# A two-layer decoder step: the inputs of two out-projection stages loaded in the stages before them, and a new order inside one

**Trace summary.** One profiled execution on the slowest core, in us unless ns is written; L12 is line 12 of the kernel. 1 busy time (PEld: TensorE's weight loads), 2 busy tenths in 40 slices (PEclk: granted clock), 3 DMA queues, 4 the chain that ended last, 5 costly groups with the idle time before them and its releaser, 6 DMA issues. The chain is left out here.

```text
span 3273.2 us, 53842 instructions
## 1 busy us (share of the span) xinstructions
PE 2982.2 (91%) x19892; PEld 2614.0 (80%) x19892; DVE 1611.9 (49%) x2528; ACT 1212.3 (37%) x2892; POOL 857.7 (26%) x1223
## 2 busy tenths in 40 slices
PE   7999999889999779989799999999848999995999
PEld 6777899878888667755599999999648999994767
DVE  4562143078888644321455555541037776764251
ACT  5421111189999634322312121211135555552000
POOL 2230000056666511122000000000057766651020
PEclk9999999989999889999799999999959999997999
DMA  4443111173042277798422221222044445435233
GB/s 131 124 140 105 46 40 40 74 168 80 17 91 50 65 229 242 234 315 269 139 79 72 65 78 59 78 79 72 31 109 121 118 120 133 107 94 167 86 119 122
DMA packets 403888, 368.91 MB, mean 113 GB/s; under 512 B 84172, under 2 KB 328081, under 8 KB 398501
## 3 DMA queue, kind: packets, MB, share of 16 engines
q1 hardware_dynamic: 382249, 328.90, 33.9%
q0 software_dynamic: 10240, 33.56, 3.1%
q10 hardware_dynamic: 11168, 3.40, 0.5%
HBM read 251.13 MB, written 114.84 MB: 112 GB/s over the span
## 5 line engine op out<-in xcount | busy, mean ns | idle before, releaser
L1840 PE MATMUL D_ps_y<-D_xT_hi,D_w_hi 128*128 128x416 f32 x1280 | 452.8, 354 | 9.5 <-DVE D_xT_lo L1976 9.5
L1841 PE MATMUL D_ps_y<-D_xT_lo,D_w_hi 128*128 128x416 f32 x1280 | 449.1, 351 | 0.0
L1842 PE MATMUL D_ps_y<-D_xT_hi,D_w_lo 128*128 128x416 f32 x1280 | 448.6, 350 | 0.0
L978 DVE TENSOR_TENSOR_SCAN B_left<-B_ps_z,B_left,B_one 128x512 f32<-128x512 f32 (+3 forms) x272 | 289.7, 1110 | 19.1 <-ACT B_ps_z L939 16.7
L1023 POOL TENSOR_TENSOR B_a<-B_take,B_left 128x512 f32<-128x512 f32 (+3 forms) x272 | 255.8, 958 | 140.6 <-PE B_ps_a L891 82.8
L1840 PEld LDWEIGHTS D_ps_y<-D_xT_hi,D_w_hi 128*128 128x128 f32 x1280 | 240.5, 188 | 12.1 <-issue 9.6
L1842 PEld LDWEIGHTS D_ps_y<-D_xT_hi,D_w_lo 128*128 128x128 f32 x1280 | 240.6, 188 | 3.1
L1841 PEld LDWEIGHTS D_ps_y<-D_xT_lo,D_w_hi 128*128 128x128 f32 x1280 | 241.2, 188 | 2.0
L937 ACT ACTIVATE B_take<-B_ps_z,B_bias 128x512 f32<-128x512 f32 (+3 forms) x320 | 208.5, 652 | 25.5 <-PE B_ps_z L881 18.5
L876 PE MATMUL B_ps_z<-B_qk 128*128 128x128 f32 (+3 forms) x928 | 191.9, 339 | 20.2 <-DVE B_bias L964 19.5
L1640 POOL MEMSET G_ones<- 128x128 f32 x1 | 0.2, 205 | 783.6 <-POOLq L129 783.6
(11 more groups left out here) (404 smaller groups left out, 6876.0 us busy)
## 6 DMA issues: line engine op xcount, KB each, us to landing
scratch_strips<-D_out SPq DMA_DIRECT2D x32, 1040.0 KB, 4.8
scratch_turned<-A_turned SPq DMA_DIRECT2D x64, 256.0 KB, 2.9
C_pg<-in_cache_k POOLq DMA_DIRECT2D x64, 256.0 KB, 4.0
C_pg<-in_cache_k SPq DMA_DIRECT2D x64, 256.0 KB, 3.3
C_pg<-in_cache_v SPq DMA_DIRECT2D x64, 256.0 KB, 4.7
C_pg<-in_cache_v POOLq DMA_DIRECT2D x64, 256.0 KB, 5.3
D_w_raw<-in_w_in_odd SPq DMA_DIRECT2D x32, 512.0 KB, 5.9
B_qk<-scratch_turned SPq DMA_DIRECT2D x30, 384.0 KB, 11.5
```

Of the source, the lines that this page charges most:

```text
L978: dve.tensor_tensor_scan(buf[:, hh, at:at + w][:, ::-1], p_z[n % Z][:, 0:w][:, ::-1], one[:, 0:1].to_broadcast([P, w]), buf[:, hh, at + w: ...
L1840: pe.matmul(dst, w_hi[:, slot, k, :], xT_hi[:, k, cols], start=(k == 0), stop=False)
L1841: pe.matmul(dst, w_hi[:, slot, k, :], xT_lo[:, k, cols], start=False, stop=False)
L1842: mm = pe.matmul(dst, w_lo[:, slot, k, :], xT_hi[:, k, cols], start=False, stop=(k == KC - 1))
```

**Starting point.**

| | us |
|---|---|
| median of 3 runs | 3273.0 |
| profiled execution, its own time | 3274.89 |
| its span, first to last instruction | 3273.2 |
| stage C, 1126.6 to 1578.3 | 451.7 |
| C's first projection matmul | 1175.09 |
| C's key tiles, by the distance of their x_out: without chain steps | 25.6, 27.6, 27.6 |
| the two with the first half's chain steps | 27.4, 29.3 |
| C's value tiles from 1411.4 on | 21.4, 21.3, 20.4, 20.9, 20.2, 18.9 |
| stage F, 2974.2 to 3273.2 | 299.0 |
| mean granted TensorE clock | 0.956 of 2.4 GHz |

**Reference program.**

```python
# layer 0, after the input projection (stage A) and the prompt's attention (stage B)
q, k = rms_norm(q, q_g), rms_norm(k, k_g)
k_all = concat([k_past, k]); v_all = concat([v_past, v])      # 2048 paged keys per sequence
sb = stick_breaking_block(q, k_all, v_all, sb_bias, ...)       # sample group
mix = concat([pool_y, sb]) * silu(gate)
h1 = h + mix @ w_out_even                                      # 1024 -> 1024, then rms_norm
# layer 1, after its input projection (D) and the prompt's delta rule (E)
o, state = gated_delta_rule(q, k, v, g, beta, state)           # sample group in F
y = h1 + (rms_norm(o) * silu(z)) @ w_out_odd
```

**Modification.** Two new classes, Ahead and AheadF, own tiles and semaphores that live across two stages.

- In B, SP loads the page table and C's eleven tables ahead of the store of its third chunk, all eight parts of w_out ahead of the fourth (into C's tiles aT, left, own and xn, which C fills later), and two pages ahead of the fifth; POOL loads two pages at the start of the third head pair.
- C begins with one position. Tiles 0 and 1 are cut in *eighths* (two k-steps), each with a position, so a page group comes twice as often there; later tiles stay at quarters. The split of w_out stands in the first positions.
- The side work of a tile is spread over the quarters: `norm` is parted into `squares` and `norm`; x_out at quarter 0, squares at 1, m_hi at 1 and 2, norm at 2, the gate at 1, residuals at 0 and 2, m_lo of the next tile at 3. SP's stores and loads move with them.
- The sample tile is taken second to last, the last prompt tile last (`tile(t)` swaps the two).
- In E, SP loads F's four src parts, six tables and the first part of w_out_odd at the end of slot 16. In F, w's part 0 has a buffer of its own, and SP begins with o and h1 of tile 0.

What stood in one row between two bank copies is now divided by them. The diff, cut to its core:

```diff
+class Ahead:
...
+        self.aT = sb("aT", [P, self.GROUPS, NPG + 1, P])
+        self.left = sb("left", [P, self.NK + 1])
+        self.own = sb("own", [P, self.GROUPS, W0])
+        self.xn = sb("xn", [P, DM])
+        self.pg_held = sb("pg_held", [P, self.HELD, W0])
...
+        self.loads = [(self.qT2[:, 0, :, :], io["turned"][:, :, 3, NT * P:NT * P + NS]),
+                      (self.qT2[:, 1, :, :], io["turned"][:, :, 0, NT * P:NT * P + NS]),
+                      (self.k_new2[:, 0, :, :], io["turned"][:, :, 1, NT * P:NT * P + NS]),
+                      (self.k_new2[:, 1, :, :], io["turned"][:, :, 2, NT * P:NT * P + NS]),
+                      (self.v_new[:, :], io["v_sample"].rearrange("o b t h d -> (o b t) (h d)")),
+                      (self.bias_h[:, :], io["sb_bias"].rearrange("o h -> h o")),
+                      (self.ident[:, :], const("ident")), (self.row_head[:, :], const("row_head")),
+                      (self.mask_new[:, :], const("mask_new")), (self.own_head[:, :], const("own_head")),
+                      (self.to_token[:, :], const("to_token"))]
...
+    def load_pages(self, eng, io, odd):
+        for n in range(odd, self.HELD, 2):
+            phys = eng.value_load(self.table[0:1, n * NPG:n * NPG + 1], min_val=0, max_val=io["cache_k"].shape[1] - 1)
+            eng.dma_start(self.pg_held[:, n, :], io["cache_k"][0, bass.ds(phys, 1), :, :, :].rearrange(
+                "o p h d -> p (o h d)")).then_inc(self.s_page[n], 16)
+
+    def w_raw(self, k):
+        if k < 4:
+            return self.aT[:, :, :, :].rearrange("p g j i -> p (g j i)")[:, k * DM:(k + 1) * DM]
+        if k < 6:
+            return self.left[:, (k - 4) * DM:(k - 3) * DM]
+        return self.own[:, :, :].rearrange("p g n -> p (g n)") if k == 6 else self.xn[:, :]
...
+                    if half == 2:
+                        sp.dma_start(ahead.table[:, :], io["page_table"].rearrange("b n -> (b n)").unsqueeze(0)).then_inc(
+                            ahead.s_table, 16)
+                        load_all(sp, ahead.s_in, ahead.loads)
+                    if half == 3:
+                        for k in range(KC):
+                            sp.dma_start(ahead.w_raw(k), io["w_out_even"][0, k * P:(k + 1) * P, :]).then_inc(ahead.s_w, 16)
+                    if half == 4:
+                        sp.wait_ge(ahead.s_table, 16)
+                        ahead.load_pages(sp, io, 0)
...
+                if pr == 2 and t == j == hh == 0:
+                    pool.wait_ge(ahead.s_table, 16)
+                    ahead.load_pages(pool, io, 1)
...
+        FINE = 2
+
+        def subs(j):
+            return 2 if j < FINE else 1
+
+        k_at = {p: p for p in range(KG)}
+        v_at = {KG + 1 + n: n for n in range(KG)}
...
+        def tile(t):
+            return {NT - 1: NT, NT: NT - 1}.get(t, t)
...
             load_group(sp, 1, 0)
-            for pos in positions:
-                t = pos // 4
-                if pos < 0:
-                    for k in range(2 * (pos + PRE) + 2, min(KC, 2 * (pos + PRE) + 4)):
-                        load_w(k)
-                    if pos == -PRE:
-                        load_mix(1)
-                    if pos == -1:
-                        for n in range(2):
-                            sp.wait_ge(s_wlo, KC - 1 + n)
-                            load_x(n)
-                if group_after(pos) is not None:
-                    load_group(sp, group_after(pos), 0)
-                if pos >= 0 and pos % 4 == 0 and t + 2 <= NT:
-                    sp.wait_ge(s_mlo, 2 * t + 2)
-                    sp.wait_ge(s_mhi, 2 * t + 1)
-                    load_mix(t + 2)
-                if pos >= 0 and pos % 4 == 3:
-                    store_h1(t)
-                    if t >= 1:
-                        store_xT(t - 1)
-                        if t + 1 <= NT:
-                            next_x(t - 1)
-            store_xT(NT - 1)
+            load_mix(1)
+            load_x(0)
+            load_x(1)
+            next_group(sp, 0, 0)
+            p = 1
+            for j in range(NT - 1):
+                for i in range(4):
+                    for _ in range(subs(j)):
+                        next_group(sp, p, 0)
+                        p += 1
+                    if i == 0:
+                        sp.wait_ge(s_mlo, 2 * j + 2)
+                        sp.wait_ge(s_mhi, 2 * j + 1)
+                        load_mix(j + 2)
+                    if i == 1 and j >= 2:
+                        store_xT(j - 2)
+                    if i == 1 and j >= 1:
+                        store_h1(j - 1)
+                    if i == 3 and j >= 1:
+                        next_x(j - 1)
...
+                    for part in range(subs(j)):
+                        n = KC // 2 // subs(j)
+                        at = KC // 2 * (i % 2) + part * n
+                        project(j, i // 2, range(at, at + n))
+                        sample_work(p)
+                        p += 1
+                    if j == NT - 2 and i == 2:
+                        by_token()
+                if j >= 1:
+                    turn_xn(j - 1)
+            for n in range(2):
+                project(SAMPLE, n, range(KC))
+            turn_xn(SAMPLE - 1)
...
+            def split_w(ks):
+                for k in ks:
+                    act.activation(w_hi[:, k, :], ahead.w_raw(k), ACT.Copy).then_inc(s_whi, 1)
+
+            sample_work(0)
+            act.wait_ge(s_w, 16 * KC)
+            split_w(range(2))
+            m_hi(0, 0)
+            m_hi(0, 1)
+            split_w(range(2, 4))
+            p = 1
+            for j in range(NT - 1):
                 for i in range(4):
-                    sample_work(4 * t + i)
-                if t > 0:
-                    x_out(t - 1)
-                norm(t)
-            m_hi(NT)
-            x_out(NT - 1)
+                    for part in range(subs(j)):
+                        sample_work(p)
+                        if p < 3:
+                            split_w(range(2 * p + 2, 2 * p + 4))
+                        if p == 3:
+                            act.wait_ge(s_wlo, KC)
+                        p += 1
+                    if i == 0 and j >= 2:
+                        x_out(j - 2)
+                    if i == 1 and j >= 1:
+                        squares(j - 1)
+                    if i in (1, 2) and j < NT - 2:
+                        m_hi(j + 1, i - 1)
+                    if i in (2, 3) and j == NT - 2:
+                        m_hi(SAMPLE, i - 2)
+                    if i == 2 and j >= 1:
+                        norm(j - 1)
...
+            def split_w(ks):
+                for k in ks:
+                    dve.wait_ge(s_whi, k + 1)
+                    dve.tensor_tensor(w_lo[:, k, :], ahead.w_raw(k), w_hi[:, k, :].bitcast(F32), ALU.subtract).then_inc(s_wlo, 1)
+
+            sample_work(0)
+            gate_o(0)
+            split_w(range(2))
             m_lo(0)
-            for pos in range(-PRE, 0):
-                sample_work(pos)
-                for k in range(2 * (pos + PRE), 2 * (pos + PRE) + 2):
-                    dve.wait_ge(s_whi, k + 1)
-                    dve.wait_ge(s_w[k % 2], k // 2 * 16 + 16)
-                    dve.tensor_tensor(w_lo[:, k, :], w_raw[:, k % 2, :], w_hi[:, k, :].bitcast(F32),
-                                      ALU.subtract).then_inc(s_wlo, 1)
-            for t in range(NT):
-                if t < NT - 1:
-                    m_lo(t + 1)
+            split_w(range(2, 4))
+            p = 1
+            for j in range(NT - 1):
                 for i in range(4):
-                    sample_work(4 * t + i)
-                    if i == 1:
-                        residual(t, 0)
-                residual(t, 1)
-            dve.wait_ge(s_tok, 1)
-            dve.tensor_copy(o_new[:, :, :], p_z[:, 0:H0 // 2 * NS].rearrange("p (q n) -> p q n", n=NS)).then_inc(s_out, 1)
-            dve.wait_ge(s_out, 1)
+                    for part in range(subs(j)):
+                        sample_work(p)
+                        if p < 3:
+                            split_w(range(2 * p + 2, 2 * p + 4))
+                        p += 1
+                    if i == 0 and j >= 1:
+                        residual(j - 1, 1)
+                    if i == 1 and j < NT - 2:
+                        gate_o(j + 1)
+                    if i == 2:
+                        residual(j, 0)
+                    if i == 2 and j == NT - 2:
+                        dve.wait_ge(s_tok, 1)
+                        dve.tensor_copy(o_new[:, :, :], p_z[:, 0:H0 // 2 * NS].rearrange("p (q n) -> p q n", n=NS)).then_inc(
+                            s_out, 1)
+                        dve.wait_ge(s_out, 1)
+                        gate_o(SAMPLE)
+                    if i == 3:
+                        m_lo(j + 1)
...
+class AheadF:
...
+        self.loads = [(self.src[:, n, :, :], io["strips"][n * H1:(n + 1) * H1, :, SEQ:SEQ + NS].rearrange("h p t -> p h t"))
```

(28 more changed lines are left out.)

392 lines of the change are left out of this document (195 added, 197 removed).

**Predicted.** TensorE's idle time in C and F was what the change could reach. 36 (C) plus 15 (F) less 2.5 (B and E) is 48.5, rounded to 50: 3224.9, or 3223 on the median's footing; likeliest range 3214 to 3232.

**After the run.** Run time went down by 1.7%.

The changed kernel takes 3217.5 us (median of four runs, 3209.1 to 3219.4) against 3273.0: a ratio of 0.9825, 95% interval [0.9808, 0.9843]. Forecast were 3223 and a gain of 50; the gain is 55.5.

| | before | after | gain | forecast |
|---|---|---|---|---|
| start to C's start | 1126.6 | 1130.1 | -3.5 | -1 |
| C | 451.7 | 402.5 | 49.2 | 36 |
| D, G and E | 1395.9 | 1397.1 | -1.2 | -1.5 |
| F | 299.0 | 288.0 | 11.0 | 15 |

What follows compares the result with a forecast made beforehand.

Steps and rivals of the forecast that it cites:

- C's start: Start of C: with early loads in SBUF, VectorE's queue sets the first projection matmul, at 1138 against 1175.1.
- Tiles 0 and 1: First two tiles of C, in eighths: 82 us together, 8.5 of it for splitting and low clock.
- Key tiles 2 to 5: In C: the bank wait and its low clock go, m_lo is 1.2 us late a tile; 105 us.
- First value matmul: In C, one quarter and the second group's last scores behind tile 5: at 1331, against 1378.4.
- Value half: C's tiles with value groups: page traffic sets the pace, so the 159.2 us are kept, to 1490.
- rival 1's half step: C's value half speeds up as stores in SP's queue move: half step 14 us, to 3209; rival's chance 0.18.
- End of C: 39 us to the last projection's end, sample tile's m_lo wait gone, 13.1 behind it; C 36 us less.
- F: Last out-projection: first half tile ends at 2993, before at 3008.5; gain 15.5, taken as 15.
- B and E: Stages that issue the early loads: they pay 1 us in B and 1.5 in E, and gain nothing.
- Rivals 2 (eighths starve): At 259 GB/s, C's tiles 0 and 1 take 105 us instead of 82: 3246; chance 0.12.
- 4 (x late): In C, a residual ahead of m_lo waits for x from HBM: 84 us over 14 tiles, 3307; chance 0.03.
- Rival 3: m_lo's gap costs the clock too in six key tiles of C: 15 us, 3238; chance 0.06.

Runs made afterwards that it cites:

- e6: The changed kernel with VectorE's m_lo(j+1) ahead of the last position's bank copies and scans of tile j: 3193.3 us, ratio 0.9783.
- e4: The changed kernel loading only the first 256 columns of each value page, all engine instructions kept: 3199.9 us.
- e2: The changed kernel with C's tables, page table, raw w_out and four held pages loaded at C's start instead of in B: 3236.0 us.
- e10: The changed kernel with the sample tile at the end of C again, tiles in their own order: 3215.7 us.
- e9: The changed kernel with VectorE's norms of the sample keys in F behind the second half tile's residual instead of ahead of it: 3206.4 us.
- e5: The changed kernel unaltered, run again for comparison on the same chip: 3214.7 us, ratio 0.9834 to the kernel before.

**Why the prediction was right, step by step.**

- **C's start.** Forecast 11 to 12 us to the first projection matmul, measured 11.3. The queue of VectorE summed from the earlier trace rows is what the trace shows, with its microsecond ahead of it (1.10) and the one for a bank (1.21).
- **Tiles 0 and 1.** Forecast 82 us, measured 77.3. 8.5 us for the splitting and the low clock were too many by some 4.5: VectorE's w_lo delayed one bank by 0.33 us, and the waits for m_lo were 1.98 and 1.21 us where 2.1 and 1.2 were forecast. Traffic ran at 261 GB/s, the lower of the two rates, and was enough, since four pages were there already.
- **Key tiles 2 to 5.** Forecast 105, measured 106.5, but the parts differ: 30.1, 27.9, 24.6 and 23.9. m_lo's gap was booked at 1.2 us a tile without a fall of the clock, and 2 more for m_lo behind a scan. It was 0.5 to 0.7 in quiet tiles and 3.67 behind the scan. No wait for a bank was above 0.35, as forecast; that the clock would hold was wrong at tile 3, where it cost 1.3 us (e6, matmuls 144 to 153). The sum came out because these errors cancelled. e6 prices m_lo's place at 11.2 us by matmul 288 (forecast: some 8 for the gaps and 2 behind a scan) and 14.1 by 672, since m_lo's place also cost the value tiles, where nothing had been booked.
- **First value matmul.** 198.0 us behind C's start, forecast 204.4; the difference is the 4.7 of tiles 0 and 1 and 3.1 us in the quarter behind tile 5, less the 1.5 of the key tiles.
- **Value half: the term of the sum that was mis-sized.** "Kept" at 159.2, measured 151.5. The limit was named rightly (e4), but it isn't all of the time. The value groups gave 6.0 us (65.8 to 59.8), as traffic rose from 303 to 323 GB/s, with a DMA share of 0.95 instead of 0.90. A wait of 2.59 us for a scan's result is gone too, and waits for m_lo (1.3) came instead. This is half of rival 1's half step. It belongs to the new order, not to the early loads: with these back in C the value half is as short (150.8 us by its first and last groups, 150.5 after, 158.8 before; e2). That the stores' new places in SP's queue did it was argued and not tried alone.
- **End of C.** Forecast 39 us to the last projection's end and 13.1 behind it; measured 40.7 and 12.2. But e10 shows the wait for m_lo gone with either order: by the rival of e10 the early token sums removed it (they were not moved back alone), and the swap of the tiles costs the tail 1.7 us.
- **C in all.** 402.5 against 415.4 forecast: 6.4 up to the first value matmul, 7.7 in the value half, and -1.7 and 0.9 at the end make up the difference but for rounding. It cancelled in part against F and the late start, so the total came nearer than its terms, and that is luck. The 1.5 us added to the sum of 48.5 had no row behind them.
- **F.** First half tile 19.2 us behind F's start, forecast 19; gain there 15.1, forecast 15. What failed is the assumption that it would stay. At matmul 72 it is 12.2: VectorE's norms of the sample keys, which wait for GpSimd, stand ahead of a residual (e9), a queue that had been hidden by the late start. At the end it is 11.0 in this trace, after a y store whose loads went 5.2 us later (3.7 to 4.3 in the seven others with this F, whose matmul 792 comes at 274.2 to 275.6). So this last loss is for the most part that of one execution, and F's 15 was nearer than 11.0 makes it look.
- **B and E.** Forecast 1 and 1.5. B's length is the same to 0.3 us (e2). E's varies by itself, from 510.4 to 519.3 us over twelve traces, with both sides' values in it, so nothing below that is measurable. The 3.5 us by which C starts late are not the change's: 2.3 of them stand at the end of A, whose code is the same, and in the twelve traces that followed C started at 1125.7 to 1129.0.

That SP would have 24 more issues in B was miscounted: it has 22, and POOL the other two. Rivals 2 (eighths starve) and 4 (x late) didn't occur. Rival 3 did in part, at tile 3.

**What to carry to other kernels.**

When a stall at an engine goes, look on the feeding engine's queue for what stands ahead of the next thing that is waited for: here m_lo's place behind bank copies and a scan cost 15 us in C, more than F's early loads gave (8.5 to 12.7), and a residual behind norms 5 us in F. An operation that frees or feeds the bottleneck belongs ahead of one that may itself wait. A gain measured at a stage's first tile must be followed to its last; comparing the n-th matmul of both kernels shows where it is given back.

**What the runs showed of the hardware.**

- E, with the same instructions, took 510.4 us in one trace and 519.3 in another, with a mean granted clock of 0.98 and 0.97. Together with A's start (its last matmul at 642.0 to 645.9) this is enough for much of the spread of 3 to 14 us that the kernels here have. Why E varies stays open. That the kernel before had shown a spread of 0.1 us in its first runs was no measure of it.

```profile
2374.70:2885.10 510.40, 482.67 (x4171) 474.86 (x4172) 354.46 (x923) 293.94 (x1174) 343.36 (x547) 0.98 0.46 118
```

```profile
2390.10:2909.40 519.30, 488.18 (x4172) 480.25 (x4173) 357.11 (x923) 294.58 (x1174) 343.41 (x547) 0.97 0.45 116
```

- A wait of 3.67 us at tile 3's start cost more than itself: with it gone (e6 against e5), 3.9 us were gained by matmul 144 and 1.3 more by 153, since the matmuls behind it no longer ran at the low clock (granted 0.55 there after the change); from 153 to 189 nothing more. The waits of 0.51 to 0.67 behind it gave back 0.8 to 0.9 each.
- Loads alone ran at 405 GB/s at F's start (2933 to 2940), the mix of pages, x and stores in C's value half at 323.
